# Loading x and the small parameters through ScalarE's DMA queue

## What was changed

The two loads of x and the load of the small parameters are issued by ScalarE, at the start of its program, into its own DMA queue. SyncE's queue begins with the two halves of weight unit 0, followed by the further units as before. Sizes, tiles and the work of all engines are the same.

```diff
@@ block.sync
             for h in range(HALVES):
-                ks, cols = slice(HK * h, HK * (h + 1)), slice(h * UW // HALVES, (h + 1) * UW // HALVES)
-                sp.dma_start(x[:, ks, :], io["x"][:, ks, :]).then_inc(x_in[h], 16)
-                if h == 0:
-                    sp.dma_start(small[:, :], io["small"]).then_inc(small_in, 16)
+                cols = slice(h * UW // HALVES, (h + 1) * UW // HALVES)
                 sp.dma_start(raw[:, 0, cols], io["w"][0, :, cols]).then_inc(first_in[h], 16)
             for n in range(1, UNITS):
@@ block.scalar
+            for h in range(HALVES):
+                ks = slice(HK * h, HK * (h + 1))
+                act.dma_start(x[:, ks, :], io["x"][:, ks, :]).then_inc(x_in[h], 16)
+                if h == 0:
+                    act.dma_start(small[:, :], io["small"]).then_inc(small_in, 16)
             act.wait_ge(consts, 4)
             act.activation(spare[:, 0:1], eps[:, :], ACT.Sqrt)
             for h in range(HALVES):
```

## What the kernel has to compute

```python
xn = rms_norm(x, norm_w)
h, gb, gc, q, k, v, g_conv, g_attn = jnp.split(xn @ w_in, SPLITS, axis=-1)
q = rms_norm(q.reshape(b, t, N_KV_HEADS, GROUP, HEAD_DIM), q_norm_w)
k = rms_norm(k.reshape(b, t, N_KV_HEADS, HEAD_DIM), k_norm_w)
# ... a gated short convolution, windowed attention with sinks, then
merged = jax.nn.sigmoid(g_conv) * y_conv + jax.nn.sigmoid(g_attn) * y_attn
x = x + merged @ w_out
xn = rms_norm(x, norm_ffn_w)
return x + (jax.nn.silu(xn @ w_gate) * (xn @ w_up)) @ w_down
```

## The kernel as it stood

| what | value |
|---|---|
| time, median of 3 runs | 306.64 us (306.35 to 307.34) |
| the profiled execution | 307.62 us, span of the slowest core 305.8 us |
| spans of the 8 cores | 302.4 to 305.8 us |
| TensorE (matmul) busy | 286.0 us, 94% of the span |
| VectorE / ScalarE / GpSimd busy | 216.6 / 173.1 / 79.8 us |
| DMA | 68.75 MB, mean 225 GB/s |

### Its profile

One profiled execution on the slowest core, in us unless ns is written; L12 is line 12 of the kernel. 1 busy time (PEld: TensorE's weight loads), 2 busy tenths in 40 slices (PEclk: granted clock), 3 DMA queues, 4 the chain that ended last, 5 costly groups with the idle time before them and its releaser, 6 DMA issues. The chain is left out here.

```text
span 305.8 us, 5553 instructions; the slowest of 8 cores (302.4 to 305.8 us)
## 1 busy us (share of the span) xinstructions
PE 286.0 (94%) x2296; PEld 274.4 (90%) x2296; DVE 216.6 (71%) x275; ACT 173.1 (57%) x256; POOL 79.8 (26%) x68
## 2 busy tenths in 40 slices
PE   0599999999999999998979989999999999899995
PEld 0489989898989988998879989999999999899995
DVE  3255493599897988887769585969697878697631
ACT  3104527393938377757568486757575757655500
POOL 1100030000000000005630056868677786300000
PEclk9999996999999999999979999999999999999999
DMA  7999666957475646476666749596969695789100
GB/s 167 334 327 314 197 224 199 320 170 264 163 263 167 248 171 249 143 269 233 220 234 200 238 148 323 190 281 234 303 229 308 195 326 210 263 284 321 36 12 19
DMA packets 12113, 68.75 MB, mean 225 GB/s; under 512 B 1828, under 2 KB 3640, under 8 KB 4152
## 3 DMA queue, kind: packets, MB, share of 16 engines
q1 hardware_dynamic: 12088, 68.39, 67.0%
HBM read 67.49 MB, written 0.90 MB: 224 GB/s over the span
## 5 line engine op out<-in xcount | busy, mean ns | idle before, releaser
L742 DVE TENSOR_TENSOR w_parts<-raw,w_parts 128x2048 fp32r<-128x2048 f32 x57 | 134.9, 2372 | 0.0
L587 ACT ACTIVATE w_parts<-raw 128x2048 fp32r<-128x2048 f32 x57 | 108.9, 1911 | 11.7 <-PE banks L376 6.5
L374 PE MATMUL banks<-x_parts,w_parts 128*128 128x288 f32 x352 | 87.2, 342 | 1.2 <-DVE whole L803 1.2
L374 PE MATMUL banks<-xn_parts,w_parts 128*128 128x292 f32 x320 | 84.1, 352 | 0.0
L376 PE MATMUL banks<-x_parts,w_parts 128*128 128x144 f32 x352 | 80.9, 230 | 0.0
L376 PE MATMUL banks<-xn_parts,w_parts 128*128 128x146 f32 x320 | 75.3, 235 | 0.0
L374 PEld LDWEIGHTS banks<-x_parts,w_parts 128*128 128x128 f32 x352 | 66.3, 188 | 1.7 <-issue 1.5
L376 PEld LDWEIGHTS banks<-x_parts,w_parts 128*128 128x128 f32 x352 | 67.5, 192 | 0.0
L374 PEld LDWEIGHTS banks<-xn_parts,w_parts 128*128 128x128 f32 x320 | 62.4, 195 | 2.5 <-issue 1.6
L376 PEld LDWEIGHTS banks<-xn_parts,w_parts 128*128 128x128 f32 x320 | 63.4, 198 | 0.0
L374 PE MATMUL banks<-hid_parts,w_parts 128*128 128x288 f32 x176 | 43.1, 340 | 1.2 <-DVE hid_parts L890 1.2
(11 more groups left out here) (140 smaller groups left out, 278.1 us busy)
## 6 DMA issues: line engine op xcount, KB each, us to landing
raw<-in_w SPq DMA_DIRECT2D x62, 1024.0 KB, 6.5
x<-in_x SPq DMA_DIRECT2D x2, 548.0 KB, 7.7
raw<-in_w SPq DMA_DIRECT2D x2, 512.0 KB, 10.9
out_y<-y SPq DMA_DIRECT2D x8, 72.0 KB, 2.6
keys_s<-in_cache_k SPq DMA_DIRECT2D x1, 128.0 KB
cache_v<-in_cache_v SPq DMA_DIRECT2D x1, 128.0 KB
out_k_own<-keys SPq DMA_DIRECT2D x1, 128.0 KB, 7.6
out_v_own<-v SPq DMA_DIRECT2D x1, 128.0 KB, 6.5
```

The source lines that it names most:

```text
L374: pe.matmul(out[:, 0:2 * width], block_of(n, i, 0), parts[:, k, :, :].rearrange("p e c -> p (e c)"), start=first, stop=last, skip_group_ch ...
L587: act.activation(w_parts[:, m % SLOTS, 0, :], raw[:, n % RAW, :], ACT.Copy).then_inc(w_hi, 1)
L742: dve.tensor_tensor(w_parts[:, m % SLOTS, 1, :], raw[:, n % RAW, :], w_parts[:, m % SLOTS, 0, :].bitcast(F32), ALU.subtract).then_inc(w_lo, 1)
```

## Timing with the edit

New time over old: 1.0065, so slower.

Three executions of the changed kernel took 308.36 to 309.35 us, five of the kernel before 306.35 to 307.34 (median 306.93): a ratio of 1.0065, with a 95% interval of 1.0047 to 1.0082. By that ratio it is slower by 2.0 us. The profiled execution of the change took 309.35 us, its slowest core 307.5 us (before: 307.62 and 305.8). Two more executions of the change (326.05 and 342.75 us) and some of the experiments, among them the profiled one with small in front of x (0.90 on four cores), had cores at a lower granted clock, and their times are left out everywhere.

What follows compares the result with a forecast made beforehand. The prediction took TensorE, busy 94% of the span from its first matmul, to bound the kernel. Landing 0.5 us earlier and weighing x for 0.3 us summed to -0.2 us, so 306.4 us, range 304.6 to 308.2.

Steps and rivals of the forecast that it cites:

- the weighing of x is no longer hidden: On VectorE, once x half 0 is there: weighing x, hidden until now, adds about 0.3 us before TensorE starts.
- That no bandwidth is won: At the early loads: no byte is saved, and the DMA engines are full either way, share 0.99 and 0.95.
- x half 0 and weight half 0 end together near 10.97 us on the slowest core, perhaps 0.5 us earlier: At the first loads: two queues sharing the engines evenly land both near 10.97 us, perhaps 0.5 us earlier.
- The second halves of x and of the weight unit both end near 15.1 us: In unit 0's loads: both land near 15.1 us, x still weighed in time for the second half at about 15.8.
- The way to slower that was named: In unit 0: x half 1 lands at about 18 us, TensorE stands 2.6 us, time 309.2 us; chance of slower 0.28.
- That a shift of the first unit reaches the end nearly whole: From the first matmul on: TensorE is busy 94% of the span, so a shift should reach the end nearly whole.
- the sum: Before TensorE's first matmul: -0.5 us for earlier landing plus 0.3 us for weighing x gives -0.2 us, so 306.4 us.

## Looking back

### Why the prediction was wrong

The prediction was 306.4 us, no change, with 304.6 to 308.2 as its range. The profiled execution took 309.35 us, and by the ratio of the times the kernel became 2.0 us (0.65%) slower.

**The main cause.** TensorE starts 2.5 us later (median of the cores: 11.4 us instead of 8.9), because the small parameters landed at 10.8 us instead of 5.65. They hold the norm weight with which VectorE weighs x, and without it TensorE has nothing to multiply. The first half of x (x half 0) and these parameters stood first in a single queue; now they share the DMA engines, row by row, with a stream of weights, most of which TensorE does not need yet. On the slowest core SyncE's queue moved 119 packets with 0.50 MB from 8 to 10 us and ScalarE's 127 packets with 0.16 MB. The first half of the first weight unit (weight half 0) had landed at about 8.7 us and x half 0 at 9.1, both medians; the parameters were what was missing. With the two queues kept and only the weights behind weight half 0 held back until the parameters were there, the first matmul began at 9.6 us, so 1.8 of the 2.5 us came back. The rest is what the prediction had named: x half 0 and weight half 0 land together, and the weighing of x is no longer hidden. That run did not win the time back (ratio 1.0111): the weights that were held came late, and the first unit that ScalarE splits into a high and a low part landed at 34.9 us instead of 32.9.

**That no bandwidth is won: right.** It said that the DMA engines are full either way (with a share of 0.99, where the row reads 1.00). By 9 us 1.71 MB had come with the change and 1.65 before. The Trainium skill's page "DMA: Bandwidth & Descriptors", in its section on issuing engines, has DMAs issued by different engines run on the same 16 DMA engines and interleave, and these numbers agree.

**x half 0 and weight half 0 end together near 10.97 us on the slowest core, perhaps 0.5 us earlier: right, and the step that failed hangs on it.** They landed at 10.68 and about 10.4 us on the slowest core. The prediction let TensorE start 0.3 us after that. It left out the small parameters, without which x can't be weighed: they stand behind x half 0 and landed 1.55 us after it on that core (12.23). In the kernel before they took 0.2 to 0.5 us there. Their 38 KB are 128 rows of 304 bytes, as many packets as a half of x has, and beside them SyncE's queue moved as many packets of weights. When they were put in front of x, x half 0 came 1.8 us later (10.9 instead of 9.1). The same page of the Trainium skill, in its section on queues, rings and completion order, has a DMA engine go round its queues at the granularity of packets; the equal packet counts, the delay by the short rows and the next point agree with it, with a single row as the packet of this trace. From small to the first matmul it was 0.59 us, not 0.3.

**The second halves of x and of the weight unit both end near 15.1 us: wrong for both.** The weight half landed at about 12.1 us on the slowest core, beside the small parameters. The second half of x (x half 1) landed at 17.08 us there and at 16.8 at the median (before: 13.75 and 11.7). It ran beside weight unit 1, whose rows are of 8 KB, where those of x are of 4.4. With the rows of units 1 and 2 cut to 4 KB, x half 1 came 3.7 us after the small parameters instead of 5.1 (medians, core by core). But its lateness cost little: with it 2.5 us earlier, unit 1 began 0.4 us earlier.

**The way to slower that was named** was x half 1 at about 18 us, TensorE standing for 2.6 us, and 309.2 us. That the time fits is luck, for the reason does not: the stop was in front of the first matmul. Where x half 1 was the last to come, on cores 0 and 3, TensorE waited 0.3 us for it.

**That a shift of the first unit reaches the end nearly whole: only in part.** Unit 1, the next weight unit, began 2.7 us later at the median, the first unit with split weights 1.6 us. On cores 5 and 7 the delay at unit 1 (1.7 and 1.9 us) reached the first split unit whole. On the other six part of it went into a wait that the kernel before had there, and whose end the DMA sets. Core 1 before, then after:

```profile
33.20 1.91 ACT L587 ACTIVATE w_parts<-raw 128x2048 fp32r<-128x2048 f32 x1 [5.50 <-DMA raw<-in_w]
...
45.66 1.92 PE L425 MATMUL banks<-blockones,q_sq 128*128 128x2 f32 x16 [1.38 <-POOL q_s L300]
```

```profile
33.41 1.91 ACT L584 ACTIVATE w_parts<-raw 128x2048 fp32r<-128x2048 f32 x1 [1.17 <-DMA raw<-in_w]
...
47.59 1.95 PE L422 MATMUL banks<-blockones,q_sq 128*128 128x2 f32 x16
```

The weight unit that ScalarE splits first lands at 33.2 and 33.4 us, though it was issued at 22.4 us before and at 26.9 after, when TensorE had freed its buffer. Before, ScalarE stood 5.50 us for it, and so did the query work behind it on ScalarE, VectorE and GpSimd, for whose copy q_s TensorE waited 1.38 us. Now TensorE comes so late that it finds the copy done. On this core 4.5 us of delay at unit 1 (18.13 to 22.67) became 1.9 at these query sums. From the first split unit on nothing more is lost: to the end every core took 255.0 to 257.7 us in both kernels, 255.0 to 255.3 where its mean granted clock was 0.994 and 257.0 to 257.7 where it was 0.983.

**One core read for eight.** The landing of weight half 0 at 10.97 us, from which the sum started, was the latest of the eight; the others had it at 7.5 to 10.1. The cores with the early start lost most. On core 4, the slowest after the change, the first matmul moved from 7.76 to 12.82 us; it is 1.85 us later than core 7's 10.97.

**A term that the sum does not have.** The time from the first matmul to unit 1 differs by core, 10.0 to 11.2 us before and 10.3 to 11.5 after, and core 4 after the change is the longest. There 5 or 6 matmul records began in each 2 us until 19 us, then 10 or 11; single ones took from 796 down to 392 ns. On core 7 before it was 5 in the first 2 us, 8 in the next and then 10 or 11. TensorE had stood idle until its first matmul. The ratio is that of TensorE's two levels of 1.2 and 2.4 GHz, but the granted clock of all these stretches reads 1.00, so that the clock is the reason is not shown. Why the slower pace lasted longer on core 4 is open; it is not a wait for the loads.

### What to carry to other kernels

When one queue already keeps the DMA engines busy, as here, a second one changes the order of arrival and not the bandwidth; ask for each load what will stand beside it, packet by packet, and whether it is needed sooner. Here a load of 128 short rows took as many turns as one of 128 long rows, so that 38 KB were as late as 548. What starts the main engine belongs together, in the order of need, ahead of everything that is only prefetched; and read the landings on all cores before pricing a change at the start.

### What the runs showed of the hardware that was not expected

- Two queues with loads waiting moved about as many packets as each other, whatever their size: 119 packets with 0.50 MB and 127 with 0.16 MB in the same 2 us. So the arrival of a load depends on the row size of the load in the other queue: with rows of 4 KB instead of 8 KB beside it, the last 548 KB of x came 3.7 us after the load in front of it instead of 5.1.
- VectorE's multiplication of a 128x274 tile, 0.36 us at the median, took 1.13 us where GpSimd's copy of x (1.11 us) ran at the same time; four of them took 1.99 to 2.00 us instead of 1.18. When the copy fell on the first four tiles instead of the last four, TensorE's start was 0.9 us later.
- The first loads of all kernels here are slow: about 1.65 MB by 9 us (mean of the cores), so 184 GB/s, and 1.23 MB in the next 4 us of the kernel before, so 307 GB/s.
